# Modulation of layer 1 moved from the front stage into the shared stage of a two-layer RG-LRU / attention / PEER kernel

## Chip, cores and metric

One core of one Trainium2 chip. The metric is the device time of one execution in microseconds; the kernel before took 4457.15 us (median of 3 runs, 4453.42 to 4466.47).

## The reference

```python
DEPTH = 2; D = 1024; SEQ = 512; CTX = 256; PEER_HEADS = 8; TOPK = 16; N_KEYS = 128
for i in range(DEPTH):
    sh1, sc1, g1, sh2, sc2, g2 = split(silu(c) @ mod_w[i] + mod_b[i], 6)            # 1024 x 6144
    csh1, csc1, cg1, csh2, csc2, cg2 = split(silu(c_ctx) @ mod_w[i] + mod_b[i], 6)
    h_lat, h_ctx = x * (1 + sc1) + sh1, ctx * (1 + csc1) + csh1
    y_ctx, y_lat = rglru(h_ctx, h_lat) if i == 0 else attention(h_ctx, h_lat)
    x = layer_norm(alpha * x + g1 * y_lat)
    x = layer_norm(alpha * x + g2 * peer(x * (1 + sc2) + sh2))
    if i == 0:                                    # the context is needed by layer 1
        ctx = layer_norm(alpha * ctx + cg1 * y_ctx)
        ctx = layer_norm(alpha * ctx + cg2 * peer(ctx * (1 + csc2) + csh2))

def peer(h):   # per token and head: 16 of 16384 experts
    q = (h @ w_q).reshape(tokens, 8, 2, 128)
    s = einsum('chpd,pnd->chpn', q, sub_keys)
    # top 16 of each half, top 16 of their 256 sums, softmax -> g, idx
    w = g * gelu(einsum('chkd,cd->chk', u_tab[idx], h))
    return einsum('chk,chkd->cd', w, v_tab[idx])
```

All is float32. The context's recurrence runs first; its last state starts the latent one.

## The kernel before

The front forms the modulation vectors of both layers as rows (two conditions on two partitions, four lanes of partitions side by side, 2 MB of weights a pair of k-chunks, five buffers) and puts them into an HBM scratch. Group 0 is formed first; its rows go to HBM and come back turned, as shift and scale columns, and then the context's RG-LRU runs in chunks of 128 channels, with two modulation pairs put into each chunk's slots on TensorE until the six groups are done. The shared stage then works on the context's PEER experts (16 groups of 8 slots, each slot two gathered experts) and runs, in the same slots and in the background, the remaining queries, the turn of the latent tokens, the latent RG-LRU, and its projection. One PEER stage for the latent tokens, the attention stages, and a last PEER stage follow. Each PEER slot is a chain of gather, dot product on VectorE, GELU and diagonal on ScalarE, and matmuls on TensorE; a gather is issued when TensorE has used its ring slot. In the PEER stages the queries of a head are computed with tokens on partitions, copied, turned on TensorE, copied again and scored.

Of the kernel before, what the change touches and what calls it, by code (L numbers as in the profile page):

```python
# [30 lines left out]
P = 128  # L31
# [361 lines left out]
class Carry:  # L393

    def __init__(self, nc, stack):
        def sb(name, shape):
            return stack.enter_context(nc.sbuf_tensor(f"carry_{name}", shape, F32))

        self.cols = sb("cols", [P, NC, COLS])  # L400
        self.decay = sb("decay", [P, NC, 2, 3])
        self.gbias = sb("gbias", [P, NC, 4])
        self.state = sb("state", [P, NC, 2])
        self.hcol = sb("hcol", [P, 2, 2, KC])
        self.h2 = sb("h2", [P, CTX_TILES, D])
        self.region = sb("region", [P, 19456])
        self.h2T = self.region[:, 17408:19456].rearrange("p (k n) -> p k n", k=KC)

def front(nc, a, mod, x, ident, carry):  # L410

    GROUPS, LANES, PAIRS = DEPTH * MOD // (4 * HALF), 4, KC // 2
    NBUF, WORK = 5, 4096
    lane = [slice(32 * j, 32 * j + 2) for j in range(LANES)]
    with Stage(nc, "front") as s:
# [3 lines left out]
        silu = s.sb("silu", [P, KC, 2])  # L419
# [3 lines left out]
        hrow = s.sb("hrow", [32, P])  # L423
# [6 lines left out]
        cond_in, bias_in, ctx_in, x_in, cols_in, hrow_in, wo_in, rows_in, row0_out = (  # L430
            s.sem(n) for n in ("cond_in", "bias_in", "ctx_in", "x_in", "cols_in", "hrow_in", "wo_in", "rows_in", "row0_out"))
# [7 lines left out]
        by_lane = mod.rearrange("c (g j n) -> j c g n", g=GROUPS, j=LANES)  # L439
        bias = a["mod_b"].rearrange("l n -> (l n)").rearrange("(a g j n) -> j a g n", a=1, g=GROUPS, j=LANES)  # L440
        xT = ps[:, 0:4, :].rearrange("p b n -> p (b n)").rearrange("p (k n) -> p k n", k=KC)
        hcol_bank = ps[:, 6, 0:32]
# [4 lines left out]
        with nc.Block() as block:  # L447

            @block.sync
            def _(sp):  # L450
# [30 lines left out]
                sp.wait_ge(row_out, 16 * LANES * (GROUPS - 1))  # L481
# [3 lines left out]
                sp.dma_start(ln[:, 1, :], row_of(a["ln_b"][0, 0])).then_inc(rows_in, 16)  # L485
                sp.wait_ge(x_in, 16)

            @block.gpsimd
            def _(pool):
                for g in range(1, GROUPS):  # L490
# [3 lines left out]
                pool.wait_ge(row_out, 16 * LANES * (GROUPS - 1))  # L494

            @block.tensor
            def _(pe):
# [19 lines left out]
                pe.wait_ge(hrow_in, 32)  # L517
                nc.tensor.matmul(hcol_bank, hrow[:], ident[0:32, 0:32], start=True, stop=True).then_inc(hcol_ps, 1)
# [25 lines left out]
            def _(act):  # L544
# [8 lines left out]
                act.wait_ge(row_done, LANES)  # L553
                for j in range(LANES):
                    act.dma_start(by_lane[j][:, 0, :], row[lane[j], 0, :]).then_inc(row0_out, 16)
                act.wait_ge(row0_out, 16 * LANES)
                for c in range(2):
                    act.dma_start(hrow[16 * c:16 * c + 16, :], mod[c, 0:2 * D].rearrange("(r n) -> r n", n=P)).then_inc(hrow_in, 16)
                act.wait_ge(xT_ps, 1)
                act.wait_ge(hcol_done, 1)  # L560
                for k in range(KC // 2):
                    last = nc.scalar.activation(lru.hT[:, k, :], xT[:, k, :], ACT.Identity, scale=carry.hcol[:, CON, 1, k:k + 1],
                                                bias=carry.hcol[:, CON, 0, k:k + 1])
# [13 lines left out]
            def _(dve):  # L577
                dve.wait_ge(bias_in, 16 * LANES)
                for layer in range(DEPTH):
                    for j, kind in ((2, SC1), (3, SC1), (0, SC2), (1, SC2)):  # L580
                        v = row[lane[j], layer * 3 + kind // 2, :]
                        nc.vector.tensor_scalar(v, v, 1.0, None, ALU.add).then_inc(plus1, 1)
                dve.wait_ge(plus1, 4 * DEPTH)
# [26 lines left out]
                nc.vector.tensor_copy(carry.hcol[:].rearrange("p c j k -> p (c j k)"), hcol_bank).then_inc(hcol_done, 1)  # L610
                dve.wait_ge(hcol_done, 1)
                for k in range(KC // 2, KC):
                    last = nc.vector.tensor_scalar(lru.hT[:, k, :], xT[:, k, :], carry.hcol[:, CON, 1, k:k + 1],
                                                   carry.hcol[:, CON, 0, k:k + 1], ALU.mult, ALU.add)
# [601 lines left out]
def peer(nc, a, mod, h2, h2T, x, ident, layer, out):  # L1216
# [8 lines left out]
    with Stage(nc, f"peer{layer}") as s:  # L1225
# [7 lines left out]
        q = s.sb("q", [P, 2 * NK])  # L1233
# [4 lines left out]
        qT_bank, s_bank = (scorer[:, 1, n * 2 * NK:(n + 1) * 2 * NK] for n in range(2))  # L1238
# [23 lines left out]
        keys_in, q_ps, q_copied, qT_ps, qT_copied, s_ps, s_copied, sc_ready = (  # L1262
            s.sem(n) for n in ("keys_in", "q_ps", "q_copied", "qT_ps", "qT_copied", "s_ps", "s_copied", "sc_ready"))
# [10 lines left out]
        with nc.Block() as block:  # L1274
# [158 lines left out]
            def _(act):  # L1433
# [18 lines left out]
                def copy_q(u, n):  # L1452

                    act.wait_ge(q_ps, n + 1)
                    if n >= 1:

                        act.wait_ge(qT_ps, n)
                    nc.scalar.copy(q[:], q_bank[u]).then_inc(q_copied, 1)  # L1458

                def copy_qT(n):  # L1460
                    act.wait_ge(qT_ps, n + 1)
                    if n >= 1:
# [16 lines left out]
                for h in range(PH):  # L1479
                    copy_q(h % 2, h)  # L1480
                    copy_qT(h)
# [11 lines left out]
                def group(g):  # L1493
# [4 lines left out]
                    for j in range(NJ):  # L1498
# [4 lines left out]
                        elif j == NJ // 2 and g + PH < N:  # L1503
                            copy_qT(g + PH)
# [15 lines left out]
            def _(pe):  # L1520
                def queries(tu, u, head, n, ks):

                    if ks[0] == 0 and n >= 2:
# [4 lines left out]
                    if ks[-1] == KC - 1:  # L1528
                        last.then_inc(q_ps, 1)

                def turn_queries(u, n):
                    pe.wait_ge(q_copied, n + 1)
                    if n >= 1:
                        pe.wait_ge(qT_copied, n)
                    for half in range(2):
                        last = nc.tensor.transpose(qT_bank[:, half * NK:(half + 1) * NK], q[:, half * NK:(half + 1) * NK], ident)  # L1536
                    last.then_inc(qT_ps, 1)

                def score(n):

                    pe.wait_ge(qT_copied, n + 1)
# [12 lines left out]
                for h in range(PH):  # L1554
                    pe.wait_ge(wq_in[h], 16)
                    queries(0, h % 2, lambda k: wq[:, h, k, :], h, range(KC))
                    turn_queries(h % 2, h)
                    score(h)
                for cond, tu, t, pair in tiles():
# [5 lines left out]
                    for g in range(t * PH, (t + 1) * PH):  # L1565
                        u, n = g % 2, g + PH
                        for j in range(NJ):
# [9 lines left out]
                            if j in (0, 1):  # L1577
                                queries(1 - tu, u, lambda k: wq[:, g % PH, k, :], n, range(j * KC // 2, (j + 1) * KC // 2))
                            elif j == 3:
                                turn_queries(u, n)  # L1580
                            elif j == 5:
# [3 lines left out]
def peer_context(nc, a, mod, h2, h2T, x, ident, carry):  # L1585
# [8 lines left out]
    with Stage(nc, "both") as s:  # L1594
# [5 lines left out]
        keys = s.sb("keys", [P, 2, NK])  # L1600
        qT = [s.sb(f"qT{u}", [P, 2, T * P]) for u in range(2)]
        sc = s.sb("sc", [P, N, 2 * NK])
        iota = s.sb("iota", [P, TOPK])
# [14 lines left out]
        wq = [span(u * KC * 2 * NK, KC * 2 * NK).rearrange("p (k n) -> p k n", k=KC) for u in range(3)]  # L1618
# [10 lines left out]
        held, slots_granted, iota_in, keys_in, rows2_in = (s.sem(n) for n in ("held", "slots_granted", "iota_in", "keys_in", "rows2_in"))  # L1629
# [16 lines left out]
        with nc.Block() as block:  # L1646

            @block.sync
            def _(sp):
                def load_wq(h):  # L1650
                    if h >= EARLY:
                        sp.wait_ge(q_ps, h - EARLY + 1)
# [58 lines left out]
            def _(dve):  # L1711
# [114 lines left out]
                dve.wait_ge(iota_in, 16)  # L1826
                for u in range(2):
# [5 lines left out]
                    route_share(u, u)  # L1833
                hold()
                beside = background()
                for g in range(N):
                    u, t, more = g % 2, g // PH, g + 2 < N
                    for j in range(NJ):
# [17 lines left out]
                        next(beside, None)  # L1856
                    if more:
# [9 lines left out]
            def _(act):  # L1867
# [30 lines left out]
                def scale_turned(k):  # L1898
                    act.wait_ge(xT_ps, k + 1)
                    nc.scalar.activation(lru.hT[:, k, :], side[:, k % 4, :], ACT.Identity, scale=carry.hcol[:, LAT, 1, k:k + 1],  # L1900
                                         bias=carry.hcol[:, LAT, 0, k:k + 1]).then_inc(hT_done, 1)
# [61 lines left out]
            def _(pe):  # L1963
                def queries(h, half):
                    if half == 0:
                        pe.wait_ge(wq_in[h % 3], (h // 3 + 1) * 16)
# [92 lines left out]
                pe.wait_ge(keys_in, 16)  # L2059
# [5 lines left out]
                for g in range(N):  # L2065
                    for j in range(NJ):
# [7 lines left out]
                        next(beside, None)  # L2074
                for _ in beside:
                    pass
# [112 lines left out]
```

## Time and profile before

| | before |
|---|---|
| median of 3 runs | 4457.15 us |
| the profiled execution's own time | 4455.84 us |
| its span | 4454.1 us |
| TensorE busy | 3623.7 us (81%) |
| VectorE busy | 2876.9 us (65%) |
| ScalarE busy | 1285.4 us (29%) |
| GpSimd busy | 1459.7 us (33%) |
| HBM read | 1503.08 MB, 340 GB/s over the span |

The span is the time between the first and the last record of the profiled execution, and the shares are of this span. The front lasts from 3 to about 337 us, the shared stage from there to about 1290 us. The shares are averages over stages that have different limits.

### The profile page before, as it was taken

What the parts mean: (1) busy time and instruction counts of PE and PEld (TensorE: products, weight loads), DVE (VectorE), ACT (ScalarE), POOL (GpSimd) and SP (SyncE); (2) the same over time, 40 slices, a digit from 0 to 9 for tenths busy, and PEclk for the clock granted to TensorE, in tenths of its full rate; (3) what the DMA queues carried; (4) which work ended last, traced back from release to release, by engine and by line L of the source; (5) the groups of instructions that cost most, each with busy time, mean ns of one, the idle gap of its engine ahead of it and who ended that gap; (6) DMA issues with size and microseconds to landing.
All of it is one profiled execution on the core that took longest, in us unless ns stands there. A gap on an engine that the chain in (4) does not pass through costs nothing. (4 is left out here: it accounts for less than half of the span.)

```text
span 4454.1 us, 34750 instructions
## 1 busy us (share of the span) xinstructions
PE 3623.7 (81%) x9586; PEld 1740.3 (39%) x9586; DVE 2876.9 (65%) x7005; ACT 1285.4 (29%) x3068; POOL 1459.7 (33%) x1320
## 2 busy tenths in 40 slices
PE   5677899998968888888887877886888888888876
PEld 3345444433434333433443324444433333343332
DVE  2344566777556777777777764634776776777775
ACT  1331244444122222222222221331222222222221
POOL 0002332323213444444444440001444444444443
PEclk8888999998989999999999999998999999999899
DMA  6637898989778999999999992115999999999998
GB/s 276 279 155 284 310 354 309 346 317 353 287 295 348 407 405 407 402 413 408 410 406 409 419 420 82 64 50 232 369 402 401 402 412 399 405 411 408 411 416 348
DMA packets 224260, 1518.00 MB, mean 341 GB/s; under 512 B 25288, under 2 KB 30056, under 8 KB 53832
## 3 DMA queue, kind: packets, MB, share of 16 engines
q0 software_dynamic: 186112, 1346.54, 75.2%
q1 hardware_dynamic: 37824, 169.19, 9.6%
q8 instruction: 74, 1.21, 0.1%
q14 instruction: 114, 0.93, 0.1%
q10 hardware_dynamic: 136, 0.13, 0.0%
HBM read 1503.08 MB, written 12.68 MB: 340 GB/s over the span
## 5 line engine op out<-in xcount | busy, mean ns | idle before, releaser
L1571 PE MATMUL peer_acc<-peer_ring,peer_diag 128*128 128x512 f32 x4096 | 1994.4, 636 | 478.5 <-ACT peer_diag L1449 478.1
L1318 POOL DMA_INDIRECT peer_ring<-in_uv,peer_idx x1024 | 1171.1, 1144 | 1584.4 <-PE peer_acc L1571 1217.0
L1368 DVE SCALAR_TENSOR_TENSOR peer_ring<-peer_ring,peer_h2b 128x1024 f32<-128x1024 f32 x1024 | 1238.3, 1224 | 432.1 <-DMA peer_ring<-in_uv,peer_idx 420.9
L1571 PEld LDWEIGHTS peer_acc<-peer_ring,peer_diag 128*128 128x128 f32 x4096 | 800.2, 202 | 1547.6 <-issue 878.8
L2070 PE MATMUL both_acc<-both_ring,both_diag 128*128 128x512 f32 x1024 | 489.7, 624 | 109.4 <-ACT both_diag L1883 109.3
L1442 ACT ACTIVATE peer_gelu<-peer_dots 128x2 f32<-128x2 f32 x512 | 104.4, 204 | 1566.3 <-DVE peer_ring L1368 1565.9
L1706 POOL DMA_INDIRECT both_ring<-in_uv,both_idx x256 | 268.7, 1050 | 741.3 <-PE both_acc L2070 528.7
L1449 ACT ACTIVATE peer_diag<-eye_sb,peer_weight 128x128 f32<-128x128 f32 x1024 | 355.2, 394 | 116.9 <-DVE peer_weight L1387 115.5
L2070 PEld LDWEIGHTS both_acc<-both_ring,both_diag 128*128 128x128 f32 x1024 | 199.0, 199 | 378.9 <-issue 226.0
L1755 DVE SCALAR_TENSOR_TENSOR both_ring<-both_ring,carry_h 128x1024 f32<-128x1024 f32 x256 | 303.8, 1221 | 22.5 <-DMA both_ring<-in_uv,both_idx 20.4
L1527 PE MATMUL peer_scorer<-peer_wq,peer_h2Tb 128*128 128x256 f32 x1024 | 245.6, 386 | 28.8 <-DMA peer_keys<-in_sub_keys 28.8
L1527 PEld LDWEIGHTS peer_scorer<-peer_wq,peer_h2Tb 128*128 128x128 f32 x1024 | 198.0, 195 | 100.3 <-issue 77.9
L1387 DVE TENSOR_TENSOR peer_weight<-peer_gelu,peer_share 128x2 f32<-128x2 f32 x512 | 82.6, 161 | 212.3 <-ACT peer_gelu L1442 212.3
L1775 DVE TENSOR_TENSOR both_weight<-both_gelu,both_share 128x2 f32<-128x2 f32 x128 | 20.7, 162 | 205.4 <-ACT both_gelu L1876 205.4
L230 PE MATMUL both_side<-carry_region 128*128 128x512 f32 x320 | 145.5, 592 | 0.0
L1876 ACT ACTIVATE both_gelu<-both_dots 128x2 f32<-128x2 f32 x128 | 26.1, 204 | 375.4 <-DVE both_ring L1755 375.1
L505 PE MATMUL front_ps<-front_work,front_silu 128*2 128x512 f32 x384 | 62.9, 791 | 73.1 <-DMA front_work<-in_mod_w 73.1
L1458 ACT COPY peer_q<-peer_scorer 128x256 f32<-128x256 f32 x64 | 23.8, 371 | 254.9 <-PE peer_scorer L1527 254.9
L1883 ACT ACTIVATE both_diag<-eye_sb,both_weight 128x128 f32<-128x128 f32 x256 | 88.8, 394 | 29.3 <-DVE both_weight L1775 29.3
L493 POOL DMA_DIRECT2D mod_scratch<-front_row x20 | 10.4, 529 | 264.0 <-DVE front_row L588 264.0
L241 PE MATMUL both_side<-carry_region 128*128 128x512 f32 x208 | 92.5, 592 | 0.0
L230 PEld LDWEIGHTS both_side<-carry_region 128*128 128x128 f32 x320 | 60.8, 190 | 76.7 <-issue 76.7
(253 smaller groups left out, 3342.5 us busy)
## 6 DMA issues: line engine op xcount, KB each, us to landing
front_work<-in_mod_w SPq DMA_DIRECT2D x24, 2048.0 KB, 14.5
carry_region<-in_w_in SPq DMA_DIRECT2D x40, 512.0 KB, 6.8
peer_wq<-in_peer_wq SPq DMA_DIRECT2D x16, 1024.0 KB, 14.8
peer_ring<-in_uv,peer_idx POOLq DMA_INDIRECT x1024, 10.4
carry_region<-in_gate_w SPq DMA_DIRECT2D x12, 768.0 KB, 6.7
carry_region<-in_peer_wq SPq DMA_DIRECT2D x8, 1024.0 KB, 8.3
front_work<-in_lru_w_out SPq DMA_DIRECT2D x1, 5120.0 KB, 15.4
carry_region<-in_lru_w_out SPq DMA_DIRECT2D x2, 2560.0 KB, 22.3
```

What stands on the lines that cost most here:

```text
L230: last = nc.tensor.matmul(out, w[:, k, :], self.hT[:, k, :], start=k == 0, stop=k == KC - 1)
L241: last = nc.tensor.matmul(out, self.gate_w[c % W][:, m, d, part, :], self.xc[other % 4], start=m == 0, stop=m == len(near(c)) - 1)
L1318: pool.indirect_dma_start(out=ring[:, k % RING, :], out_offset=None, in_=a["uv"], in_offset=bass.IndirectOffsetOnAxis(ap=idx[u][:, k:k + 1 ...
L1368: nc.vector.scalar_tensor_tensor(row, row, 1.0, h2b[tu][:], ALU.mult, ALU.mult, accum_out=dots[u][:, k:k + 1]).then_inc(dot_done, 1)
L1442: nc.scalar.activation(gelu[u][:, part], dots[u][:, part], ACT.Gelu).then_inc(gelu_done, 1)
L1449: last = nc.scalar.mul(diag[:, k % RING, :], ident, weight[u][:, k:k + 1])
L1527: last = nc.tensor.matmul(q_bank[u], h2Tb[tu][:, k, :], head(k), start=k == 0, stop=k == KC - 1)
L1571: last = nc.tensor.matmul(acc[:, t % 2, h, :], diag[:, k % RING, :], ring[:, k % RING, D + h * HALF:D + (h + 1) * HALF], start=g % PH == 0 ...
L1706: pool.indirect_dma_start(out=ring[:, k % RING, :], out_offset=None, in_=a["uv"], in_offset=bass.IndirectOffsetOnAxis(ap=idx[u][:, k:k + 1 ...
L1755: nc.vector.scalar_tensor_tensor(row, row, 1.0, carry.h2[:, t, :], ALU.mult, ALU.mult, accum_out=dots[u][:, k:k + 1]).then_inc(dot_done, 1)
L1883: last = nc.scalar.mul(diag[:, k % RING, :], ident, weight[u][:, k:k + 1])
L2070: last = nc.tensor.matmul(acc[:, g // PH, h, :], diag[:, k % RING, :], ring[:, k % RING, D + h * HALF:D + (h + 1) * HALF], start=g % PH == ...
```

## The change

The front forms only layer 0's three groups, and its group 0 becomes columns by small matmuls against the identity instead of a trip through HBM. The sub-keys, the index vector and three heads' query weights of the shared stage are loaded at the end of the front. In the shared stage layer 1's three groups are formed in 24 pieces of one k-chunk each, one piece behind each slot of the first batches, 1 MB each, two buffers, in a part of the carried region that is free then. The PEER stages compute the queries already turned, so one transpose, one copy and one buffer go.

```diff
@@ class Carry
+        self.keys = sb("keys", [P, 2, NK])
+        self.iota = sb("iota", [P, TOPK])
+        self.wq = [self.region[:, u * size:(u + 1) * size].rearrange("p (k n) -> p k n", k=KC) for u in range(3)]
+        self.silu = sb("silu", [P, KC, 2])
@@ front
-    GROUPS, LANES, PAIRS = DEPTH * MOD // (4 * HALF), 4, KC // 2
+    GROUPS, LANES, PAIRS = MOD // (4 * HALF), 4, KC // 2
@@ front, sync
                 lru.load_g(sp, 0)
-                load_mod(4)
                 lru.load_x(sp, 1)
                 lru.load_gate(sp, 0)
                 lru.load_g(sp, 1)
+                load_mod(4)
...
-                    if c == 5:
+                    if c == 3:
                         sp.dma_start(x[:, CTX_TILES:, :], a["x"].rearrange("(t p) d -> p t d", p=P)).then_inc(x_in, 16)
...
+                sp.dma_start(carry.keys[:], a["sub_keys"][0]).then_inc(ahead_in, 16)
+                sp.dma_start(carry.iota[:], a["iota"].rearrange("(a n) -> a n", a=1).broadcast_to([P, TOPK])).then_inc(ahead_in, 16)
+                sp.wait_ge(lru.g_ps, NC)
+                for h in range(3):
+                    sp.dma_start(carry.wq[h], a["peer_wq"][0, h]).then_inc(ahead_in, 16)
                 sp.wait_ge(x_in, 16)
+                sp.wait_ge(ahead_in, 16 * 5)
@@ front, tensor
-                pe.wait_ge(hrow_in, 32)
-                nc.tensor.matmul(hcol_bank, hrow[:], ident[0:32, 0:32], start=True, stop=True).then_inc(hcol_ps, 1)
+                pe.wait_ge(row_done, LANES)
+                for j in range(LANES):
+                    for c in range(4):
+                        last = nc.tensor.matmul(ps[:, 4 + j, 2 * c:2 * c + 2], row[lane[j], 0, c * P:(c + 1) * P],
+                                                ident[lane[j], 32 * j:32 * j + 2], start=True, stop=True)
+                last.then_inc(hcol_ps, 1)
@@ front, scalar
-                act.wait_ge(row_done, LANES)
-                for j in range(LANES):
-                    act.dma_start(by_lane[j][:, 0, :], row[lane[j], 0, :]).then_inc(row0_out, 16)
-                act.wait_ge(row0_out, 16 * LANES)
-                for c in range(2):
-                    act.dma_start(hrow[16 * c:16 * c + 16, :], mod[c, 0:2 * D].rearrange("(r n) -> r n", n=P)).then_inc(hrow_in, 16)
@@ peer, scalar
                         act.wait_ge(s_ps, n)
-                    nc.scalar.copy(qT[:], qT_bank).then_inc(qT_copied, 1)
+                    nc.scalar.copy(qT[:], q_bank[u]).then_inc(q_copied, 1)
@@ peer, tensor
-                    for k in ks:
-                        last = nc.tensor.matmul(q_bank[u], h2Tb[tu][:, k, :], head(k), start=k == 0, stop=k == KC - 1)
+                    for half in halves:
+                        for k in range(KC):
+                            last = nc.tensor.matmul(q_bank[u][:, half * NK:(half + 1) * NK], head(k)[:, half * NK:(half + 1) * NK],
+                                                    h2Tb[tu][:, k, :], start=k == 0, stop=k == KC - 1)
...
-                    turn_queries(h % 2, h)
@@ peer_context (the shared stage), sync
-                load_wq(0)
-                sp.dma_start(keys[:], a["sub_keys"][0]).then_inc(keys_in, 16)
-                sp.dma_start(iota[:], a["iota"].rearrange("(a n) -> a n", a=1).broadcast_to([P, TOPK])).then_inc(iota_in, 16)
-                for h in range(1, PH):
-                    load_wq(h)
-                lru.load_gate(sp, 0)
-                sp.wait_ge(q_ps, PH)
-                lru.load_x(sp, 0)
-                lru.load_g(sp, 0)
+                def load_mod(n):
+                    if n >= 2:
+                        sp.wait_ge(mod_used, n - 1)
+                    sp.dma_start(mod_w[n % 2], a["mod_w"][GROUPS * KC // 2 + n // 2][:, :, n % 2, :]).then_inc(mod_in[n % 2], 16)
+                for j in range(LANES):
+                    sp.dma_start(row[lane[j]], bias[j].broadcast_to([2, GROUPS, HALF])).then_inc(bias_in, 16)
+                load_mod(0)
+                load_mod(1)
+                for n in range(2, PIECES):
+                    if n % 2 == 0 and EARLY + n // 2 - 1 < PH:
+                        load_wq(EARLY + n // 2 - 1)
+                    load_mod(n)
+                    if n == Q_SLOTS:
+                        lru.load_gate(sp, 0)
+                        sp.wait_ge(q_ps, PH)
+                        lru.load_x(sp, 0)
+                        lru.load_g(sp, 0)
                 for c in range(1, NC):
                     lru.load_x(sp, c)
                     lru.load_g(sp, c)
@@ peer_context, vector, behind the first part of slots g = 1 to 3, j = 0
+                        if j == 0 and 1 <= g <= GROUPS:
+                            add_rows(g - 1)
@@ peer_context, scalar
+                        if g * NJ + j == PIECES + 2:
+                            act.wait_ge(row_done, GROUPS * LANES)
+                            for lane_j in range(LANES):
+                                act.dma_start(by_lane[lane_j], row[lane[lane_j]]).then_inc(row_out, 16)
+                        if g * NJ + j == SCALED + 2 * SLOTS:
+                            act.wait_ge(row_out, 16 * LANES)
@@ peer_context, tensor, behind each slot's background work
+                        n = g * NJ + j
+                        if n < PIECES:
+                            if n >= 2 * KC and n % KC == 0:
+                                pe.wait_ge(row_done, (n // KC - 1) * LANES)
+                            pe.wait_ge(mod_in[n % 2], (n // 2 + 1) * 16)
+                            for lane_j in range(LANES):
+                                last = nc.tensor.matmul(acc[lane[lane_j], 1, n // KC % 2, :], carry.silu[:, n % KC, :], mod_w[n % 2][:, lane_j, :],
+                                                        start=n % KC == 0, stop=n % KC == KC - 1)
+                            last.then_inc(mod_used, 1)
```

## Rows read from the trace of the kernel before

**Rows 1.** Groups by line, 53 to 320 us: busy us, mean ns, idle before, releasers.

```profile
L505 PE MATMUL front_ps<-front_work,front_silu 128*2 128x512 f32 x320 | 50.6, 767 | 54.6 <-DMA front_work<-in_mod_w 54.6
```

**Rows 2.** Timeline, 36 to 55 and 335 to 353 us: start, duration, instruction, idle before.

```profile
38.28 1.17 ACTq L555 DMA_DIRECT2D mod_scratch<-front_row  x4
...
51.95 0.63 PE L518 MATMUL front_ps<-eye_sb,front_hrow 32*128 32x32 f32 x2 [19.25 <-DMA front_hrow<-mod_scratch]
...
335.25 1.01 ACT L572 COPY carry_region<-front_ps 128x1024 f32<-128x1024 f32 x1 [7.42 <-PE front_ps L539]
...
343.13 9.56 PE L1971 MATMUL both_side<-carry_region 128*128 128x256 f32 x32 [7.92 <-DMA both_keys<-in_sub_keys]
```

**Rows 3.** Stretches: length, busy (instructions) by engine, granted clock, DMA share, GB/s.

```profile
400.00:450.00 50.00, 44.59 (x168) 29.58 (x167) 21.58 (x55) 10.54 (x26) 12.94 (x12) 1.00 0.80 295
...
500.00:600.00 100.00, 94.11 (x219) 41.20 (x218) 66.20 (x166) 26.09 (x65) 33.18 (x32) 0.97 0.92 350
...
1300.00:2600.00 1300.00, 1060.11 (x2615) 499.67 (x2614) 933.73 (x2437) 353.11 (x978) 553.91 (x483) 0.94 0.98 400
```

More of the change, by code:

```diff
@@ L403, in __init__ @@
         self.state = sb("state", [P, NC, 2])
-        self.hcol = sb("hcol", [P, 2, 2, KC])
+        self.hcol = sb("hcol", [P, 2, KC, 2])
+        self.keys = sb("keys", [P, 2, NK])
+        self.iota = sb("iota", [P, TOPK])
         self.h2 = sb("h2", [P, CTX_TILES, D])
@@ L418, in front @@
         cond = s.sb("cond", [P, KC, 2])
-        silu = s.sb("silu", [P, KC, 2])
+        silu = carry.silu
         work = s.sb("work", [P, NBUF * WORK])
@@ L429, in front @@
         ln = work[:, 3 * WORK + 3 * D:3 * WORK + 5 * D].rearrange("p (j n) -> p j n", j=2)
-        cond_in, bias_in, ctx_in, x_in, cols_in, hrow_in, wo_in, rows_in, row0_out = (
-            s.sem(n) for n in ("cond_in", "bias_in", "ctx_in", "x_in", "cols_in", "hrow_in", "wo_in", "rows_in", "row0_out"))
+        cond_in, bias_in, ctx_in, x_in, cols_in, wo_in, rows_in, ahead_in = (
+            s.sem(n) for n in ("cond_in", "bias_in", "ctx_in", "x_in", "cols_in", "wo_in", "rows_in", "ahead_in"))
         row_out = s.pool_dma_sem("row_out")
@@ L438, in front @@
             s.sem(n) for n in ("o_ps", "step", "var_done", "root_done", "h2_ready", "h2T_ps", "h2T_done"))
-        by_lane = mod.rearrange("c (g j n) -> j c g n", g=GROUPS, j=LANES)
-        bias = a["mod_b"].rearrange("l n -> (l n)").rearrange("(a g j n) -> j a g n", a=1, g=GROUPS, j=LANES)
+        by_lane = mod[:, 0:MOD].rearrange("c (g j n) -> j c g n", g=GROUPS, j=LANES)
+        bias = a["mod_b"][0].rearrange("(a g j n) -> j a g n", a=1, g=GROUPS, j=LANES)
         xT = ps[:, 0:4, :].rearrange("p b n -> p (b n)").rearrange("p (k n) -> p k n", k=KC)
-        hcol_bank = ps[:, 6, 0:32]
         def out_bank(t):
@@ L480, in _ @@
                 sp.dma_start(wo, a["lru_w_out"].rearrange("(k p) n -> p k n", p=P)).then_inc(wo_in, 16)
-                sp.wait_ge(row_out, 16 * LANES * (GROUPS - 1))
+                sp.wait_ge(row_out, 16 * LANES * GROUPS)
                 for j, kind in enumerate((G1, SC2, SH2)):
@@ L485, in _ @@
                 sp.dma_start(ln[:, 1, :], row_of(a["ln_b"][0, 0])).then_inc(rows_in, 16)
+                sp.dma_start(carry.keys[:], a["sub_keys"][0]).then_inc(ahead_in, 16)
[3 more added lines that the diff above has]
+                    sp.dma_start(carry.wq[h], a["peer_wq"][0, h]).then_inc(ahead_in, 16)
                 sp.wait_ge(x_in, 16)
+                sp.wait_ge(ahead_in, 16 * 5)
             @block.gpsimd
             def _(pool):
-                for g in range(1, GROUPS):
+                for g in range(GROUPS):
                     pool.wait_ge(row_done, (g + 1) * LANES)
@@ L493, in _ @@
                         pool.dma_start(by_lane[j][:, g, :], row[lane[j], g, :]).then_inc(row_out, 16)
-                pool.wait_ge(row_out, 16 * LANES * (GROUPS - 1))
+                pool.wait_ge(row_out, 16 * LANES * GROUPS)
             @block.tensor
@@ L561, in _ @@
                 for k in range(KC // 2):
-                    last = nc.scalar.activation(lru.hT[:, k, :], xT[:, k, :], ACT.Identity, scale=carry.hcol[:, CON, 1, k:k + 1],
-                                                bias=carry.hcol[:, CON, 0, k:k + 1])
+                    last = nc.scalar.activation(lru.hT[:, k, :], xT[:, k, :], ACT.Identity, scale=carry.hcol[:, 1, k, CON:CON + 1],
+                                                bias=carry.hcol[:, 0, k, CON:CON + 1])
                 last.then_inc(hT_done, 1)
@@ L578, in _ @@
                 dve.wait_ge(bias_in, 16 * LANES)
[L579 to L583, printed above, removed]
+                for j, kind in ((2, SC1), (3, SC1), (0, SC2), (1, SC2)):
+                    v = row[lane[j], kind // 2, :]
+                    nc.vector.tensor_scalar(v, v, 1.0, None, ALU.add).then_inc(plus1, 1)
+                dve.wait_ge(plus1, 4)
                 def add_rows(g):
@@ L609, in _ @@
                 dve.wait_ge(hcol_ps, 1)
-                nc.vector.tensor_copy(carry.hcol[:].rearrange("p c j k -> p (c j k)"), hcol_bank).then_inc(hcol_done, 1)
+                nc.vector.tensor_copy(carry.hcol[:].rearrange("p j (l k) c -> p (j l) (k c)", l=2), ps[:, 4:8, 0:8]).then_inc(hcol_done, 1)
                 dve.wait_ge(hcol_done, 1)
                 for k in range(KC // 2, KC):
-                    last = nc.vector.tensor_scalar(lru.hT[:, k, :], xT[:, k, :], carry.hcol[:, CON, 1, k:k + 1],
-                                                   carry.hcol[:, CON, 0, k:k + 1], ALU.mult, ALU.add)
+                    last = nc.vector.tensor_scalar(lru.hT[:, k, :], xT[:, k, :], carry.hcol[:, 1, k, CON:CON + 1],
+                                                   carry.hcol[:, 0, k, CON:CON + 1], ALU.mult, ALU.add)
                 last.then_inc(hT_done, 1)
@@ L1237, in peer @@
         q_bank = [scorer[:, 0, u * 2 * NK:(u + 1) * 2 * NK] for u in range(2)]
-        qT_bank, s_bank = (scorer[:, 1, n * 2 * NK:(n + 1) * 2 * NK] for n in range(2))
+        s_bank = scorer[:, 1, 0:2 * NK]
         g2 = s.sb("g2", [P, 2, D])
@@ L1261, in peer @@
         h2T_in = [s.sem(f"h2T_in{u}") for u in range(2)]
-        keys_in, q_ps, q_copied, qT_ps, qT_copied, s_ps, s_copied, sc_ready = (
-            s.sem(n) for n in ("keys_in", "q_ps", "q_copied", "qT_ps", "qT_copied", "s_ps", "s_copied", "sc_ready"))
+        keys_in, q_ps, q_copied, s_ps, s_copied, sc_ready = (
+            s.sem(n) for n in ("keys_in", "q_ps", "q_copied", "s_ps", "s_copied", "sc_ready"))
         h2_in = [s.sem(f"h2_in{u}") for u in range(2)]
@@ L1502, in group @@
                             copy_q(u, g + PH)
-                        elif j == NJ // 2 and g + PH < N:
-                            copy_qT(g + PH)
                         elif j == NJ // 2 + 1 and g + 2 < N:
@@ L1520, in _, with queries, score @@
             def _(pe):
-                def queries(tu, u, head, n, ks):
-                    if ks[0] == 0 and n >= 2:
+                def queries(tu, u, head, n, halves):
+                    if halves[0] == 0 and n >= 2:
                         pe.wait_ge(q_copied, n - 1)
-                    for k in ks:
-                        last = nc.tensor.matmul(q_bank[u], h2Tb[tu][:, k, :], head(k), start=k == 0, stop=k == KC - 1)
-                    if ks[-1] == KC - 1:
+                    for half in halves:
+                        for k in range(KC):
+                            last = nc.tensor.matmul(q_bank[u][:, half * NK:(half + 1) * NK], head(k)[:, half * NK:(half + 1) * NK],
+                                                    h2Tb[tu][:, k, :], start=k == 0, stop=k == KC - 1)
+                    if halves[-1] == 1:
                         last.then_inc(q_ps, 1)
-                def turn_queries(u, n):
+                def score(n):
                     pe.wait_ge(q_copied, n + 1)
[L1533 to L1541, printed above, removed]
                     if n >= 1:
@@ L1555, in _ @@
                     pe.wait_ge(wq_in[h], 16)
-                    queries(0, h % 2, lambda k: wq[:, h, k, :], h, range(KC))
-                    turn_queries(h % 2, h)
+                    queries(0, h % 2, lambda k: wq[:, h, k, :], h, (0, 1))
                     score(h)
@@ L1577, in _ @@
                             if j in (0, 1):
-                                queries(1 - tu, u, lambda k: wq[:, g % PH, k, :], n, range(j * KC // 2, (j + 1) * KC // 2))
+                                queries(1 - tu, u, lambda k: wq[:, g % PH, k, :], n, (j,))
                             elif j == 3:
-                                turn_queries(u, n)
-                            elif j == 5:
                                 score(n)
@@ L1599, in peer_context @@
         diag = s.sb("diag", [P, RING, P])
-        keys = s.sb("keys", [P, 2, NK])
         qT = [s.sb(f"qT{u}", [P, 2, T * P]) for u in range(2)]
         sc = s.sb("sc", [P, N, 2 * NK])
-        iota = s.sb("iota", [P, TOPK])
+        keys, iota, wq = carry.keys, carry.iota, carry.wq
         stats, mv = s.sb("stats", [P, 2, 6]), s.sb("mv", [P, 4])
@@ L1616, in span @@
             return carry.region[:, first:first + size]
-        wq = [span(u * KC * 2 * NK, KC * 2 * NK).rearrange("p (k n) -> p k n", k=KC) for u in range(3)]
+        GROUPS, LANES, PIECES = MOD // (4 * HALF), 4, MOD // (4 * HALF) * KC
+        lane = [slice(32 * j, 32 * j + 2) for j in range(LANES)]
+        mod_w = [span(13312 + u * LANES * HALF, LANES * HALF).rearrange("p (j n) -> p j n", j=LANES) for u in range(2)]
+        row = span(7680, GROUPS * HALF).rearrange("p (g n) -> p g n", g=GROUPS)
+        by_lane = mod[:, MOD:2 * MOD].rearrange("c (g j n) -> j c g n", g=GROUPS, j=LANES)
+        bias = a["mod_b"][1].rearrange("(a g j n) -> j a g n", a=1, g=GROUPS, j=LANES)
+        mod_in = [s.sem(f"mod_in{u}") for u in range(2)]
+        bias_in, mod_used, plus1, row_done, row_out = (s.sem(n) for n in ("bias_in", "mod_used", "plus1", "row_done", "row_out"))
         wo = [span(h * 6144, NC * HALF).rearrange("p (k n) -> p k n", k=NC) for h in range(2)]
@@ L1628, in peer_context @@
                                "var_done", "root_done"))
-        held, slots_granted, iota_in, keys_in, rows2_in = (s.sem(n) for n in ("held", "slots_granted", "iota_in", "keys_in", "rows2_in"))
+        held, slots_granted, rows2_in = (s.sem(n) for n in ("held", "slots_granted", "rows2_in"))
         row_in = [s.pool_dma_sem(f"row_in{k}") for k in range(RING)]
@@ L1833, in _, with add_rows @@
                     route_share(u, u)
+                def add_rows(g):
+                    if g == 0:
+                        dve.wait_ge(bias_in, 16 * LANES)
+                        for j, kind in ((2, SC1), (3, SC1), (0, SC2), (1, SC2)):
+                            v = row[lane[j], kind // 2, :]
+                            nc.vector.tensor_scalar(v, v, 1.0, None, ALU.add).then_inc(plus1, 1)
+                        dve.wait_ge(plus1, 4)
+                    dve.wait_ge(mod_used, (g + 1) * KC)
+                    for j in range(LANES):
+                        nc.vector.tensor_tensor(row[lane[j], g, :], acc[lane[j], 1, g % 2, :], row[lane[j], g, :],
+                                                ALU.add).then_inc(row_done, 1)
                 hold()
@@ L1899, in scale_turned @@
                     act.wait_ge(xT_ps, k + 1)
-                    nc.scalar.activation(lru.hT[:, k, :], side[:, k % 4, :], ACT.Identity, scale=carry.hcol[:, LAT, 1, k:k + 1],
-                                         bias=carry.hcol[:, LAT, 0, k:k + 1]).then_inc(hT_done, 1)
+                    nc.scalar.activation(lru.hT[:, k, :], side[:, k % 4, :], ACT.Identity, scale=carry.hcol[:, 1, k, LAT:LAT + 1],
+                                         bias=carry.hcol[:, 0, k, LAT:LAT + 1]).then_inc(hT_done, 1)
                 def norm_root(t):
@@ L1965, in queries @@
                     if half == 0:
-                        pe.wait_ge(wq_in[h % 3], (h // 3 + 1) * 16)
+                        if h >= EARLY:
+                            pe.wait_ge(wq_in[h % 3], h // 3 * 16)
                         if h >= 2:
```

14 lines of the change are left out of this document (2 added, 12 removed).

## The prediction

> Two stages change. In the front, TensorE is the limiting engine together with the modulation loads: after the first columns it works on the context recurrence, and between its chunks it forms modulation groups, 50.6 us of matmuls and 54.6 us of waiting for the 2 MB loads [rows 1]. Layer 1 is 192 of those 320 matmul records, so 192 x 0.158 = 30 us leave, and I expect about 40 of the 54.6 us of waiting to leave with its half of the bytes; the eight pairs of layer 0 still crowd into the first chunks. The trip of group 0 through HBM, from the end of the adds at 38.3 us to the transpose at 52.0 [rows 2], becomes a few small matmuls, about 12 us less. Of these 82 us I take off 10, since gaps that the pairs filled will now show the recurrence's own chain of ScalarE and VectorE. Front: about -72.
>
> The shared stage begins with 8 us between the front's last copy and its first matmul [rows 2]; keys and query weights already loaded save about 5. Then it takes in 24 pieces, in slots where TensorE is at 89 to 94% and DMA at 0.80 to 0.92 [rows 3]. On TensorE that is up to 30 us. On DMA, 25 MB join some 55 MB in about 175 us at 295 to 350 GB/s; at the 400 GB/s of the later stage [rows 3] 80 MB take 200 us, so 25 us. The two overlap; with stalls behind the SyncE queue, where the recurrence's second chunk now waits for the last piece, I take +35.
>
> The two later stages lose a transpose and a copy per head. Their bulk runs at a DMA share of 0.98 [rows 3], so only the eight heads ahead of the loop can gain: -5 for both.
>
 The strongest way to the other side: 2 KB packets of the pieces slow the gathers, each of 24 slots grows by over 3 us and the front keeps a 20 us rhythm from its chain, ending near 4470. Chances: faster 0.89, within 0.3% 0.06, slower 0.05.

## The result and the profile after

The changed kernel takes 4451.71 us (median of 20 runs, 4437.51 to 4459.23) beside 4464.81 us for the kernel before in the same runs (4453.42 to 4469.25): a ratio of 0.997, with a 95% interval of 0.9962 to 0.9979. It is faster by 13 us. The profiled execution took 4437.84 us, at the fast edge of these runs, with a span of 4436.2 us; the one of before took 4455.84 us, also near the fast edge of its own, with a span of 4454.1.

| stretch of the profiled execution | before, us | after, us | difference | predicted |
|---|---|---|---|---|
| start to the front's last copy | 335.25 | 251.79 | -83.5 | -72 |
| last copy to the shared stage's first GELU | 46.2 | 39.5 | -6.7 | -5 |
| first to last GELU of the shared stage | 915.3 | 1002.4 | +87.1 | +35 |
| from there to the end | 3157.4 | 3142.5 | -14.9 | -5 |

The GELU is a good mark of the shared stage's rhythm: there is one for each of its 128 slots. The starts used here are 381.43 us (first) and 1296.7 (last) before, 291.26 and 1293.7 after.

The front. The modulation group of the changed kernel (columns as in [rows 1]), 42 to 210 us:

```profile
L514 PE MATMUL front_ps<-front_work,carry_silu 128*2 128x512 f32 x128 | 18.2, 706 | 14.3 <-DMA front_work<-in_mod_w 14.3
```

It answers to [rows 1]: 50.6 us of matmuls are now 18.2, and 54.6 us of waiting are 14.3. The timeline of the changed kernel, answering to [rows 2]:

```profile
34.82 2.83 DVE L594 TENSOR_TENSOR front_row<-front_ps,front_row 2x512 f32<-2x512 f32 x4
37.71 4.50 PE L529 MATMUL front_ps<-eye_sb,front_row 2*128 2x2 f32 x32 [6.39 <-DVE front_row L594]
...
44.52 9.35 PE L230 MATMUL front_ps<-carry_region 128*128 128x256 f32 x32 [2.31 <-ACT carry_region L569]
...
251.79 1.01 ACT L579 COPY carry_region<-front_ps 128x1024 f32<-128x1024 f32 x1 [7.42 <-PE front_ps L552]
...
254.35 8.54 PE L1992 MATMUL both_side<-carry_region 128*128 128x256 f32 x32 [2.59 <-PEq L117]
```

The columns take 4.5 us on TensorE where the trip through HBM took 14, and the recurrence starts at 44.5 us instead of 54.9, as this row of the kernel before shows:

```profile
54.89 8.62 PE L230 MATMUL front_ps<-carry_region 128*128 128x256 f32 x32 [2.31 <-ACT carry_region L562]
```

The first matmul of the shared stage now waits 2.6 us and no longer 7.9 for the keys.

The shared stage. The waits of TensorE for more than 5 us in all, 300 to 600 us of the changed kernel (us in total, times, longest):

```profile
PE both_side L1992 <- DMA carry_region<-in_peer_wq: 23.9, 4, 8.9
PE both_side L230 <- DMA carry_region<-in_w_in: 16.7, 1, 16.7
PE both_acc L2090 <- ACT both_diag L1897: 14.3, 10, 3.6
PE both_acc L2101 <- DMA carry_region<-in_mod_w: 13.7, 3, 10.5
```

The kernel before had, in its first 26 slots (375 to 590 us), no wait of TensorE for weights at all, only 35.9 us for the diagonals. The queue of SyncE in the changed kernel (start, time from the first to the end of the last of the group), and what TensorE does meanwhile:

```profile
262.92 0.37 SPq L1649 DMA_DIRECT2D carry_region<-in_peer_wq  x1
303.44 8.59 SPq L1645 DMA_DIRECT2D carry_region<-in_mod_w  x2
312.08 0.95 SPq L1649 DMA_DIRECT2D carry_region<-in_peer_wq  x1
332.00 8.59 SPq L1645 DMA_DIRECT2D carry_region<-in_mod_w  x2
340.63 0.99 SPq L1649 DMA_DIRECT2D carry_region<-in_peer_wq  x1
...
423.56 94.20 SPq L1645 DMA_DIRECT2D carry_region<-in_mod_w  x12
517.81 0.62 SPq L212 DMA_DIRECT2D carry_region<-in_w_in  x1
```

```profile
310.39 1.04 PE L2101 MATMUL both_acc<-carry_region,carry_silu 128*2 128x512 f32 x8
325.70 5.26 PE L1992 MATMUL both_side<-carry_region 128*128 128x256 f32 x16 [8.95 <-DMA carry_region<-in_peer_wq]
...
335.40 3.62 PE L1992 MATMUL both_side<-carry_region 128*128 128x256 f32 x16
...
516.13 1.04 PE L2101 MATMUL both_acc<-carry_region,carry_silu 128*2 128x512 f32 x8
537.45 5.19 PE L230 MATMUL both_side<-carry_region 128*128 128x512 f32 x8 [16.65 <-DMA carry_region<-in_w_in]
...
547.08 3.60 PE L230 MATMUL both_side<-carry_region 128*128 128x512 f32 x8
```

The weights of a head are issued at 312.08, behind a piece's load that had to wait for the piece matmuls that start at 310.39, and TensorE can begin the head's matmuls only at 325.70. The next head repeats it at 340.63. The recurrence's second x chunk stands behind twelve pieces and leaves at 517.81. In the kernel before all eight heads' loads are issued in a row, as their buffers come free:

```profile
337.97 0.33 SPq L1653 DMA_DIRECT2D carry_region<-in_peer_wq  x1
...
339.32 75.76 SPq L1653 DMA_DIRECT2D carry_region<-in_peer_wq  x7
```

Stretches of the changed kernel (columns as in [rows 3]), and then the kernel before over about the same slots:

```profile
327.00:420.00 93.00, 73.75 (x275) 43.29 (x275) 29.54 (x78) 12.85 (x32) 14.06 (x14) 0.88 0.71 267
420.00:470.00 50.00, 33.79 (x125) 14.60 (x124) 18.38 (x48) 13.39 (x28) 11.31 (x10) 0.83 0.88 343
```

```profile
413.00:506.00 93.00, 73.11 (x257) 44.38 (x257) 40.42 (x108) 26.13 (x60) 24.02 (x24) 0.96 0.76 279
```

The stage was given more bytes, yet for 93 us the DMA engines move 267 GB/s at a share of 0.71 where they moved 279 at 0.76, and only 14 gathers are issued (the GpSimd column) where there were 24. So neither TensorE nor DMA is full.

How far the changed kernel's slots lag behind the same slots of before (start of a slot's GELU, counted from the stage's first GELU; worked out from the two timelines):

| slot | 2 | 4 | 6 | 8 | 10 | 14 | 22 | 24 | 25 | 47 | 79 | 127 |
|---|---|---|---|---|---|---|---|---|---|---|---|---|
| lag, us | 2.5 | 14.5 | 24.5 | 29.4 | 40.4 | 50.8 | 58.9 | 59.0 | 83.9 | 82.9 | 82.9 | 87.1 |

The whole loss arises in the first 26 slots, in jumps about two slots behind those where the weights of heads 4 to 7 are needed (2, 4, 6 and 8), at 14, behind the 10.5 us wait for a piece, and at 25, behind the wait for the x chunk, which is needed in slot 22. Behind slot 25 the lag stays within 5 us. A lag at the last slot is good to about 4 us: the two kernels below that differ from the changed one and from the one before only in the later PEER stages have 82.8 us there instead of 87.1, and 3.2 instead of 0. At slot 79 they have 80.8 instead of 82.9, and 0.0.

### The profile page after: what moved, and what is told of

The parts are those of the page before. It is cut to its first block and busy times, and to the rows that moved or that the text cites. A ratio compares the mean times of both kernels' runs of the same rounds, so it can differ in the third digit from the quotient of the medians.

```text
span 4436.2 us, 36421 instructions
## 1 busy us (share of the span) xinstructions
PE 3606.2 (81%) x10512; PEld 1765.3 (40%) x10512; DVE 2876.0 (65%) x7005; ACT 1260.3 (28%) x3004; POOL 1475.3 (33%) x1312
## 5 line engine op out<-in xcount | busy, mean ns | idle before, releaser
L1559 PE MATMUL peer_acc<-peer_ring,peer_diag 128*128 128x512 f32 x4096 | 1972.8, 630 | 497.6 <-ACT peer_diag L1454 497.1
L1323 POOL DMA_INDIRECT peer_ring<-in_uv,peer_idx x1024 | 1191.1, 1163 | 1553.4 <-PE peer_acc L1559 1163.2
L1559 PEld LDWEIGHTS peer_acc<-peer_ring,peer_diag 128*128 128x128 f32 x4096 | 785.7, 200 | 1580.2 <-issue 865.4
L1523 PEld LDWEIGHTS peer_scorer<-peer_h2Tb,peer_wq 128*128 128x128 f32 x2048 | 253.5, 198 | 76.6 <-issue 76.6
L1523 PE MATMUL peer_scorer<-peer_h2Tb,peer_wq 128*128 128x128 f32 x2048 | 255.1, 281 | 28.8 <-DMA peer_keys<-in_sub_keys 28.8
L230 PE MATMUL both_side<-carry_region 128*128 128x512 f32 x320 | 147.1, 598 | 16.7 <-DMA carry_region<-in_w_in 16.7
L1463 ACT COPY peer_qT<-peer_scorer 128x256 f32<-128x256 f32 x64 | 23.8, 371 | 244.4 <-PE peer_scorer L1523 244.4
L1992 PE MATMUL both_side<-carry_region 128*128 128x256 f32 x256 | 65.8, 418 | 26.5 <-DMA carry_region<-in_peer_wq 23.9
## 6 DMA issues: line engine op xcount, KB each, us to landing
peer_ring<-in_uv,peer_idx POOLq DMA_INDIRECT x1024, 10.4
```

What stands on the lines that cost most here:

```text
L230: last = nc.tensor.matmul(out, w[:, k, :], self.hT[:, k, :], start=k == 0, stop=k == KC - 1)
L1323: pool.indirect_dma_start(out=ring[:, k % RING, :], out_offset=None, in_=a["uv"], in_offset=bass.IndirectOffsetOnAxis(ap=idx[u][:, k:k + 1 ...
L1523: last = nc.tensor.matmul(q_bank[u][:, half * NK:(half + 1) * NK], head(k)[:, half * NK:(half + 1) * NK], h2Tb[tu][:, k, :], start=k == 0, ...
L1559: last = nc.tensor.matmul(acc[:, t % 2, h, :], diag[:, k % RING, :], ring[:, k % RING, D + h * HALF:D + (h + 1) * HALF], start=g % PH == 0 ...
```

## Experiments

Each kernel is the changed one with one edit unless said otherwise. They ran in two sets, each with the kernel before beside it, which took 4466.87 us (median) beside the first three kernels below and the one with the old queries, and 4462.97 beside the other two. There are four runs of each of the four kernels that alter the shared stage, ten and twelve of the two that alter only the queries. The lag of the shared stage is worked out as above.

### The queue reordered

```diff
+                for h in range(EARLY, EARLY + 3):
+                    load_wq(h)
                 for n in range(2, PIECES):
-                    if n % 2 == 0 and EARLY + n // 2 - 1 < PH:
-                        load_wq(EARLY + n // 2 - 1)
-                    load_mod(n)
+                    if n in (3, 5):
+                        load_wq(EARLY + 3 + n // 4)
                     if n == Q_SLOTS:
                         lru.load_gate(sp, 0)
                         sp.wait_ge(q_ps, PH)
                         lru.load_x(sp, 0)
                         lru.load_g(sp, 0)
+                    if n == SCALED + 3:
+                        lru.load_x(sp, 1)
+                    if n == SCALED + 7:
+                        lru.load_g(sp, 1)
+                    load_mod(n)
                 for c in range(1, NC):
-                    lru.load_x(sp, c)
-                    lru.load_g(sp, c)
+                    if c > 1:
+                        lru.load_x(sp, c)
+                        lru.load_g(sp, c)
```

> The changed kernel with nothing altered but the order of the SyncE queue in the shared stage: query weights of heads 3 to 7 and the recurrence's x and g loads of its second chunk are queued ahead of a piece whose buffer comes free later than they may start. The shared stage lost 85 us over its first 26 slots against the kernel before. Theory A (loads stuck in the queue behind pieces that wait for their buffer): the jumps at slots 2, 4, 6, 10 and 25 go, the loss falls from 85 to 15 to 35 us, and the time is about 4395 us, 50 to 70 below the changed kernel's 4452. Theory B (25 MB of pieces take DMA bandwidth from gathers and weights): the same bytes in the same slots, so the loss stays at 70 or more and the time at 4440 to 4452. Theory C (pieces' matmuls on TensorE): as B.

Measured: 4410.01 us, ratio to the kernel before 0.9866 (0.9836 to 0.9897). The stage's lag falls from 87.1 to 44.7 us. The reordered kernel, 327 to 420 us:

```profile
327.00:420.00 93.00, 77.97 (x321) 41.27 (x320) 41.81 (x108) 23.71 (x55) 20.43 (x20) 0.94 0.96 372
```

and its waits of TensorE, 300 to 560 us:

```profile
PE both_acc L2108 <- DMA carry_region<-in_mod_w: 24.1, 5, 9.4
PE both_acc L2097 <- ACT both_diag L1904: 13.9, 11, 3.6
```

The same bytes, in another order, move at 372 instead of 267 GB/s, and 20 gathers are issued where the changed kernel issued 14. Theories B and C, which said that nothing would change, fall as the sole cause. But A expected 15 to 35 us of lag and 4395 us: 45 are left, TensorE still waits 24.1 us for pieces, and DMA is now nearly full (a share of 0.96). A names a cause that is shown, and puts it too large.

### 22 of the 24 piece loads left out, the queue's order kept

```diff
-                    sp.dma_start(mod_w[n % 2], a["mod_w"][GROUPS * KC // 2 + n // 2][:, :, n % 2, :]).then_inc(mod_in[n % 2], 16)
+                    if n < 2:
+                        sp.dma_start(mod_w[n % 2], a["mod_w"][GROUPS * KC // 2 + n // 2][:, :, n % 2, :]).then_inc(mod_in[n % 2], 16)
@@ tensor
-                            pe.wait_ge(mod_in[n % 2], (n // 2 + 1) * 16)
+                            pe.wait_ge(mod_in[n % 2], 16)
```

> The changed kernel in its own queue order, but only the first two pieces are loaded; the other 22 loads are left out and their waits on the SyncE queue and all matmuls stay (layer 1's modulation is thus formed from the wrong weights). 23 MB leave the first 24 slots. Theory A: the query weights and the x load still stand behind the same waits, so most of the loss stays, 45 to 75 of 85 us, and the time is 4415 to 4440. Theory B: the loss goes almost wholly and the time is about 4375. Theory C: unchanged, 4450.

Measured: 4394.03 us, ratio 0.9843 (0.9808 to 0.9878), a lag of 28.6 us. This lies between the theories. A's figure failed: with the blocked order and no bytes only 28.6 us stay, not 45 to 75. B's figure, 4375 us, is missed by 19. C, unchanged at 4450, falls. TensorE's waits for the weights fall from 23.9 to 8.1 us, and that for the x chunk from 16.7 to 0.2:

```profile
PE both_side L1993 <- DMA carry_region<-in_peer_wq: 8.1, 3, 2.9
PE both_side L230 <- DMA carry_region<-in_w_in: 0.2, 1, 0.2
```

The queue is as blocked as before, but the loads land sooner: the four loads of query weights between 300 and 560 us take 7.9 us from issue to landing (median), and 11.2 in the changed kernel. A load that is issued late is cheap when it lands quickly. So the two causes strengthen each other.

### Both edits together

> Both edits together: queue reordered, and 22 of the 24 piece loads left out (layer 1's modulation is formed from the wrong weights), all piece matmuls and adds kept. What is left over the kernel before in the first 26 slots is the price of TensorE, VectorE and ScalarE work alone. Theory A: 10 us or less below the reordered kernel with its loads, about 4380. Theory B: equal to the run without the bytes alone, about 4375. Theory C: still 4440 or more; 192 matmul records of 0.13 us are 25 us of TensorE, so C cannot explain more than 25 of the 85.

Measured: 4378.16 us, ratio 0.981 (0.9777 to 0.9844), a lag of 18.4 us. Theory C expected 4440 or more and falls; what the pieces cost in engine work, with any rest that neither edit removes, is 18 us. The four kernels' lags over the stage, in us:

| | pieces loaded | 22 of 24 loads left out |
|---|---|---|
| queue as in the change | 87.1 | 28.6 |
| queue reordered | 44.7 | 18.4 |

The order is worth 42.4 us with the bytes there and 10.2 without; the bytes are worth 58.5 us in the blocked order and 26.3 in the free one. All four of these differences are larger than the 4 us to which a lag is good; at slot 79 the order is worth 39.7 us with the bytes (82.9 against 43.2) and 10.4 without (23.4 against 13.0). Theory A expected this kernel 10 us or less below the reordered one; it is 32 us below. Theory B expected it level with the kernel that only lacks the loads; it is 16 us below that.

### Only the query weights moved ahead

As the reordered kernel, but the second x and g chunks stay behind the last piece.

> The changed kernel with only the query weights of heads 3 to 7 queued ahead of the blocked pieces; the recurrence's second x and g loads stay behind the last piece, as in the changed kernel. Theory A1 (each blocked load costs its own stall): the weights' share comes back and the 17 us wait on the x load stays, so the shared stage's loss is 55 to 62 us and the time 8 to 17 us above the fully reordered kernel, 4418 to 4427. Theory A2 (the weights are the blockage that costs; with it gone the DMA engines are full, and the x load's stall is bandwidth debt that some load pays in any order): loss 42 to 50 us, the time within 6 us of the fully reordered kernel's 4410. Theory B (order is no cause) fell with the first call.

Measured: 4410.35 us, ratio 0.9882 (0.9864 to 0.99), a lag of 47.7 us. Its waits of TensorE, 300 to 600 us:

```profile
PE both_side L230 <- DMA carry_region<-in_w_in: 15.6, 1, 15.6
PE both_acc L2103 <- DMA carry_region<-in_mod_w: 8.4, 3, 5.1
```

```profile
327.00:420.00 93.00, 78.72 (x326) 41.93 (x325) 43.17 (x110) 24.01 (x55) 20.66 (x21) 0.96 0.97 377
420.00:470.00 50.00, 45.54 (x137) 17.16 (x136) 33.16 (x83) 10.58 (x27) 13.40 (x12) 0.94 1.01 393
```

TensorE still waits 15.6 us for the x chunk, and the lag is 3 us over that of the fully reordered kernel, no more than a lag scatters (at slot 79 the two have 43.3 and 43.2 us); by the ratios the two are 7 us apart, inside both intervals. A1 asked for a lag of 55 to 62, A2 for 42 to 50: theory A2, though 7 us lies just outside its 6. With the weights free, DMA runs at a share of 0.97 to 1.01 and some load has to be late; in the fully reordered kernel it is the pieces (24.1 us), here it is the x chunk and fewer pieces (15.6 + 8.4 = 24.0). The blockage that costs is that of the query weights. The other half, only the x and g chunks moved ahead and the weights left blocked, was not run.

### The queries of the PEER stages

Twice, from both sides: the changed kernel with the old queries, and the kernel before with the new ones.

> The changed kernel with the two PEER stages' queries put back as before (tokens on partitions, copied, turned on TensorE, copied again). Theory D (the two later stages gain about 10 us by the change, as the profiled runs' stages suggest: 1.5 us in the first and 12 us in the last): the kernel becomes 5 to 14 us slower, 4457 to 4466. Rival E (the gather-bound stages hide it, and the 12 us of the last stage are scatter between runs): 4450 to 4456, the difference to the changed kernel under 4 us.

Measured: 4462.86 us, ratio to the kernel before 0.9996 (0.9978 to 1.0013), against 0.997 of the full change. That is 0.26%, about 12 us, which is nearer to theory D than to E, but the two intervals touch.

> The kernel before with only the two PEER stages' new queries (formed turned, one transpose and one copy fewer per head); nothing of the front or the shared stage changed. Theory D (the eight heads ahead of each loop take 4.75 instead of 5.53 us each, and the loop then starts 3.6 to 5.1 us earlier, in both stages): 5 to 12 us less than the kernel before, ratio 0.9973 to 0.9989. Rival E (the gather-bound loop, at a DMA share of 0.98, gives it back or hides it): ratio 0.999 to 1.001.

Measured: 4458.0 us beside 4462.97, ratio 0.9986 (0.9973 to 0.9999): 6 us faster, between 0.4 and 12. This is D's figure, but the interval also holds a part of E's range, 0.999 and above. What speaks for D beside it is the traces. The first matmul of the queries and the first of the loop, in both PEER stages, of the kernel before and then of the changed one:

```profile
1316.89 5.62 PE L1527 MATMUL peer_scorer<-peer_wq,peer_h2Tb 128*128 128x256 f32 x16 [15.27 <-DMA peer_keys<-in_sub_keys]
1370.25 6.23 PE L1571 MATMUL peer_acc<-peer_ring,peer_diag 128*128 128x512 f32 x8 [3.29 <-ACT peer_diag L1449]
...
3065.89 6.62 PE L1527 MATMUL peer_scorer<-peer_wq,peer_h2Tb 128*128 128x256 f32 x16 [13.55 <-DMA peer_keys<-in_sub_keys]
3118.25 6.04 PE L1571 MATMUL peer_acc<-peer_ring,peer_diag 128*128 128x512 f32 x8 [3.29 <-ACT peer_diag L1449]
```

```profile
1313.90 6.11 PE L1523 MATMUL peer_scorer<-peer_h2Tb,peer_wq 128*128 128x128 f32 x32 [15.36 <-DMA peer_keys<-in_sub_keys]
1362.17 5.37 PE L1559 MATMUL peer_acc<-peer_ring,peer_diag 128*128 128x512 f32 x8 [3.30 <-ACT peer_diag L1454]
...
3060.30 6.69 PE L1523 MATMUL peer_scorer<-peer_h2Tb,peer_wq 128*128 128x128 f32 x32 [13.47 <-DMA peer_keys<-in_sub_keys]
3109.09 6.17 PE L1559 MATMUL peer_acc<-peer_ring,peer_diag 128*128 128x512 f32 x8 [3.30 <-ACT peer_diag L1454]
```

The way is 53.4 and 52.4 us before, 48.3 and 48.8 after: 5.1 and 3.6 us less, 8.7 in both. Whether the loops keep all of it, these runs are too few to say.

## Why the prediction missed

The prediction was 4406 us with a range of 4372 to 4438; the kernel takes 4451.7. It is faster, as forecast, but by 13 us and not by about 50. The main cause: the shared stage became 87 us longer, where 35 had been allowed, and gave back all that the front had gained. Another 8 us of the miss are no step of the sum: it started from the kernel before at 4457 us, the median of three runs, and the median of twenty is 4465.

- The front was said to lose 30 us of layer 1's matmuls, 40 us of waiting for modulation weights, and 12 us of the trip of group 0 through HBM, and to give 10 back as gaps of the recurrence's own chain. All held but the last. The modulation's matmuls fell from 50.6 to 18.2 us, the waiting for its weights from 54.6 to 14.3, and the recurrence starts 10.4 us earlier; these make 83.1 us, and the front became 83.5 us shorter. The 10 us of newly exposed gaps did not come: TensorE's waits for ScalarE inside the recurrence are 6.7 us in both kernels. A few us more were allowed for a denser front's higher clock; the granted clock did rise, from 0.85 (42 to 336 us) to 0.91 (42 to 252 us), but no run separates what it gave.
- The preload of keys and query weights was said to save 5 us at the start of the shared stage. From the front's last copy to the first GELU it is 6.7 us less.
- The step that failed is the +35 us of the shared stage. It put up to 30 us of TensorE and 25 us of DMA side by side, let them overlap, and added some for stalls behind the SyncE queue. The size on TensorE was near: the 24 pieces take 26.7 us. What was missing is the query weights in the queue. The prediction named the queue, but for the recurrence's second chunk alone. In the change the weights of heads 4 to 7 each stand behind a piece that must wait for its buffer, so they leave about a slot ahead of their use, right behind that piece's own load. TensorE waited 23.9 us for them, the pieces' buffers came free later by as much, and the next weights left later still; in 93 us of this the DMA engines ran at a share of 0.71 (0.76 in the kernel before), so the pieces' 25 MB did not even use the bandwidth that the estimate gave them.
- With nothing changed but the order of the loads, the kernel took 4410 us beside 4467 of the kernel before, a ratio of 0.9866 against 0.997, and the shared stage's loss fell from 87.1 to 44.7 us at a DMA share of 0.96. With only the query weights moved ahead it took 4410 us as well (ratio 0.9882), although TensorE still waited 15.6 us for the recurrence's chunk. So the blockage foreseen was not the one that costs.
- The order is not the whole. With 22 of the 24 piece loads left out the stage lost 28.6 us in the blocked order, and 18.4 in the reordered one. So of the 87 us, 18 stay with neither cause (the pieces' work on the engines is the likely part; it was not split further), 26 come with the bytes in a good order, and 42 more with the bad order when the bytes are there. Without the bytes the bad order costs 10. The prediction added stalls to bandwidth; the two strengthen each other. The likely reason is that a load issued late costs by how long it takes to land: the query weights took 11.2 us from issue to landing with the pieces' loads and 7.9 without.
- The later stages were said to gain 5 us by the shorter queries. The new queries alone made the kernel before 6 us faster (0.4 to 12), and putting the old ones back into the changed kernel cost about 12 us, with intervals that touch. The loops start 5.1 and 3.6 us earlier. This agrees with the term, and the runs do not fix its size. The 14.9 us by which the rest of the profiled execution is shorter is more than this; but the length from the last stage's load of its gate rows to the end scatters by up to 16 us between profiled runs of kernels that have the same queries (1376.5 to 1392.0 us), so that figure is not used.
- The prediction also named a way to a slower kernel, near 4470 us: the 2 KB packets of the pieces slow the gathers, each of 24 slots grows by over 3 us, and the front keeps a rhythm of 20 us a chunk. The growth happened: 87 us over 26 slots are 3.3 a slot. The front's half did not: free of layer 1's groups, its chunks follow each other at 11 us (the scans of seven successive chunks start from 130.7 to 198.2 us), where it was 25 before (eight chunks, 89.6 to 262.5 us). The reason given, the packets, was not tested by a change of their size. What the traces show is that with all packets in place and only the queue reordered half of the loss was gone, and that a gather took 8.5 us from issue to landing in that kernel (median, 300 to 560 us) against 7.6 with the pieces' loads left out, which holds the effect of the bytes and of their packets together. A slot growth of this size should have carried more weight in the range.
- That the kernel is faster at all is in part luck. With the other terms as forecast, a shared stage at +87 us gives -72 - 5 + 87 - 5 = +5 us, a slower kernel; the front's 11 us beyond the forecast, for the most part the gaps that did not come, are what it takes to keep the sign.

The Trainium skill, page "DMA: Bandwidth & Descriptors", section "Rules for kernel authors", asks to issue a DMA early and to wait for it late. The trace agrees: the weights issued at 312.08 us, 4.7 us before TensorE had nothing else to do, left it idle for 8.95 us, and with the weights issued ahead of the blocked pieces TensorE has no wait for them from 300 to 560 us.

The Trainium skill, the same page, section "Issuing engines are not separate DMA queues", says that DMAs started by different engines run on the same 16 DMA engines and interleave. The trace of the kernel with the reordered queue agrees: from 300 to 560 us the gathers that GpSimd issues (first row) and the loads that SyncE issues (second row) fill 64.1% and 28.7% of the same 16 engines' time, together 92.8%. The columns are packets, MB and share.

```profile
q0 software_dynamic: 8815, 64.22, 64.1%
q1 hardware_dynamic: 12912, 28.84, 28.7%
```

## What to carry to other kernels

When a stream of loads with few buffers is put into an in-order queue, write down for every other load of that queue which wait now stands in front of it and when that wait ends, and sort the queue by the time at which each load may start; loads whose buffers are free go first. A gap in bandwidth can be spent only if the queue lets the loads out: a DMA share that falls while bytes are added (here from 0.76 to 0.71) points to a blocked queue, and a share near 1 with waits on loads (here 0.96 to 1.01) points to bandwidth. Once the share was near 1, which load stood last hardly mattered here; what is left then is to move fewer bytes, or to move them in another stretch.

## What the runs showed of the hardware

A stall of TensorE can be paid for again after it ends. In the changed kernel the half of a head's queries that starts after 8.95 us of waiting took 5.26 us for 16 matmul records, and the next, with no wait before it, 3.62; after the 16.65 us wait for the x chunk 8 records took 5.19 us, where they take 3.60 without a wait. The granted clock was 0.70 in both of the slow groups (325.7 to 331 and 537.4 to 542.6 us) and 1.00 in both of the fast ones (331 to 338 and 547 to 550.6 us), with 1.00 standing for the level of 2.4 GHz and 0.5 for that of 1.2 GHz. The price does not follow the length of the wait: the other three waits for query weights, of 6.36, 6.79 and 1.77 us, were followed by 5.92, 6.51 and 3.72 us for the same 16 records.

The gathers together with the pieces reached 393 GB/s at a share of 1.01 in the kernel with the weights moved ahead, near the 400 GB/s at a share of 0.98 that the kernel before reaches from 1300 to 2600 us, where it almost only gathers. For the same share that is 5% less (389 against 408 GB/s); the shared stage of the kernel before, without pieces, has 380 (350 at 0.92, from 500 to 600 us), so the pieces' 2 KB runs did not visibly lower the rate of this stage.
